# First loads reordered, and the memory attention run by orders of its own, in a two-block transformer kernel on one core

## The edit

In `start_sp` all tiles of x come after chunk 0, and chunks 1 to 3 after them; POOL waits for tile 7 of x to land before it issues the decay table; ACT splits chunk 2 before the sine instead of after it. In the memory attention the first half of the values moves behind the last "o" tile, the second half into the attention as filler, and xq 4 too is now inside it. `xa_steps` lists the steps of the three engines with costs and needs, and `in_time` (taken out of the last stage's planner, which keeps its orders) sets the order on each engine. The turned probabilities get places of their own (`xaT`), since the normalized memory in `ya` lives longer. Scores take banks 2 and 3, turns 0 and 1, outputs 4 and 5, fillers 7 and 6. The number of products, splits and bytes is the same.

```diff
@@ -146,6 +146,29 @@
+def in_time(tasks, behind, shared=lambda e, step, orders: []):
+
+    todo = {e: [(n, step, took, after) for n, (of, step, took, after) in enumerate(tasks) if of == e]
+            for e in ("PE", "ACT", "DVE")}
+    free, end, orders = dict.fromkeys(todo, 0.0), {}, {e: [] for e in todo}
+    while any(todo.values()):
+        best = None
+        for e, waiting in todo.items():
+            for task in waiting:
+                n, step, took, after = task
+                after = after + shared(e, step, orders)
+                if all(t in end for t in after):
+                    at = max([free[e]] + [end[t] + (0.2 if t[0] != e or e == "DVE" else 0.0) for t in after])
+                    if best is None or (at, n + behind(e, step)) < best[0:2] or at == best[0] and e != best[2]:
+                        if best is None or at < best[0] or e == best[2]:
+                            best = at, n + behind(e, step), e, task
+        at, _, e, task = best
+        todo[e].remove(task)
+        orders[e].append(task[1])
+        free[e] = end[e, task[1]] = at + task[2]
+    return orders
@@ -571,9 +594,9 @@
         sp.e.dma_start(par[:], A["params"]).then_inc(*params_in.says("params", by=16))
         for m in range(8):
             sp.e.dma_start(x[:, m, :], A["x"][m]).then_inc(*x_in[m].says(("x", "in", m), by=16))
-            if m in (0, 4):
-                weights_sp(m // 4, m // 4 + 1)
-        weights_sp(2, 4)
+            if m == 0:
+                weights_sp(0, 1)
+        weights_sp(1, 4)
@@ -748,6 +771,7 @@
         split_hi(2)
         for m in range(8):
             square("n0", m, x[:, m, :], L, None, True, slots)
+        split_hi(3)
@@ -965,6 +989,7 @@
     def hyena_pool():
         pool.e.dma_start(zf, A["zf"]).then_inc(*zf_in.says("zf", by=16))
         pool.e.dma_start(w12, A["w12"]).then_inc(*w12_in.says("w12", by=16))
+        pool.wait_ge(("x", "in", 7))
@@ -1878,18 +1903,64 @@
-    XA_BANKS = [(0, 1, 2), (0, 1, 2), (0, 1, 2), (4, 5, 6)]
-    XA_O = [3, 3, 3, 7]
-
-    def xa_order(part):
-        weave(part("attend", 0), part("queries", 5), 15, 16)
-        weave(part("attend", 1), part("queries", 7), 15, 8)
-        weave(part("attend", 2), part("attend", 3), 1, 1)
+    xaT_at = [[(y01_at, sums_at), (y01_at + 2048, sums_at + 2048)],
+              [(t_at + 3 * 4 * LK, t_at + 4 * 4 * LK), (t_at + 5 * 4 * LK, a3.at)]]
+    xaT = [[Pair(*(sb(f"xaT{z}{kc}{i}", [128, L], F32R, at)[:] for i, at in enumerate(xaT_at[z][kc]))) for kc in range(2)]
+           for z in range(2)]
+
+    FILL = [("xq", 4), ("xq", 5), ("xq", 6), ("xq", 7), ("v", 1)]
+
+    def xa_steps():
+        tasks, last = [], {}
+
+        def add(e, step, cost, *after, line=None):
+            before = last.get((e, line))
+            tasks.append((e, step, cost, [t for t in after if t is not None] + ([before] if line and before else [])))
+            last[e, line] = e, step
+
+        for what, m in FILL:
+            for k in range(8):
+                step = (what, m, k)
+                add("PE", step, 0.7 if what == "xq" else 1.4, line="fill")
+                if k == 0 or what == "v" and k % 2 == 0:
+                    add("ACT", ("chunk", m, k), 1.05, ("PE", step), line="chunk")
+                    add("DVE", ("chunk", m, k), 1.15, ("ACT", ("chunk", m, k)), line="chunk")
+            if what == "v":
+                for tt in range(2):
+                    add("ACT", ("v hi", tt), 0.6, ("PE", (what, m, 7)))
+                    add("DVE", ("v lo", tt), 0.65, ("ACT", ("v hi", tt)))
+        for m in range(8):
+            add("DVE", ("scaled", m), 0.65, ("PE", ("xq", m, 7)) if ("xq", m) in FILL else None,
+                ("DVE", ("lo", m - 3)) if m > 2 else None, line="scaled")
+            add("ACT", ("hi", m), 0.65, ("DVE", ("scaled", m)))
+            add("DVE", ("lo", m), 0.7, ("ACT", ("hi", m)), line="lo")
+        for hd in range(4):
+            for j in range(4):
+                n = 4 * hd + j - len(XA_S)
+                add("PE", ("S", hd, j), 0.75, ("DVE", ("lo", 2 * hd)), ("DVE", ("lo", 2 * hd + 1)),
+                    ("ACT", ("exp", n // 4, n % 4)) if n >= 0 else None, line="S")
+                add("DVE", ("max", hd, j), 0.55, ("PE", ("S", hd, j)),
+                    ("DVE", ("over", hd - 2, 3)) if hd > 1 else None, line="max")
+                add("ACT", ("exp", hd, j), 0.65, ("DVE", ("max", hd, j)), ("PE", ("turn", hd - 2)) if hd > 1 else None, line="exp")
+                add("DVE", ("over", hd, j), 0.5, ("ACT", ("exp", hd, j)), line="over")
+            add("PE", ("turn", hd), 1.1, *(("DVE", ("over", hd, j)) for j in range(4)),
+                ("DVE", ("t lo", hd - 1, 1)) if hd else None, line="turn")
+            for kc in range(2):
+                add("ACT", ("t hi", hd, kc), 0.55, ("PE", ("turn", hd)), ("PE", ("O", hd - 2, 1)) if hd > 1 else None)
+                add("DVE", ("t lo", hd, kc), 0.65, ("ACT", ("t hi", hd, kc)))
+            for c in range(2):
+                n = 2 * hd + c - len(XA_O)
+                add("PE", ("O", hd, c), 1.4, ("DVE", ("t lo", hd, 1)), ("DVE", ("v lo", 1)) if hd > 1 else None,
+                    ("DVE", ("o lo", n // 2, n % 2)) if n >= 0 else None, line="O")
+                add("ACT", ("o hi", hd, c), 0.6, ("PE", ("O", hd, c)))
+                add("DVE", ("o lo", hd, c), 0.65, ("ACT", ("o hi", hd, c)))
+        return in_time(tasks, lambda e, step: 1000 if step[0] in ("xq", "v", "chunk") else -20 if step[0] in ("S", "max", "exp") else 0)
 
     BESIDE = [("o", 0), ("o", 1), ("o", 2), ("k", 0), ("k", 1), ("o", 3), ("k", 2), ("k", 3), ("o", 4), ("k", 4),
-              ("k", 5), ("o", 5), ("k", 6), ("k", 7), ("o", 6), ("v", 0), ("o", 7)]
+              ("k", 5), ("o", 5), ("k", 6), ("k", 7), ("o", 6), ("o", 7)]
+    XA_S, XA_T, XA_O, XA_FILL = (2, 3), (0, 1), (4, 5), (7, 6)
+    XA_BY = xa_steps()
...
+        def first_values(quarters):
+
+            for q in quarters:
+                n = chunk_pe("xa_wv")
+                for k in range(2):
+                    last = value_step(0, n, q, k)
+                last.then_inc(*products.says(over(n), ("done", ("v2", 0)) if q == 3 else None))
+
         for t, m in BESIDE:
             if t == "o":
                 tile(bank(("r1", m), main), oblocks, 8, lambda k: mg[:, k, :], ("r1", m), lambda k: ("mg", k))
-            elif t == "k":
+            else:
                 pe.wait_ge(("mn", 7))
                 tile(bank(("k", m), main)[:, 0:256], kblocks, 8, lambda k: mn[:, k, :], ("k", m))
-            else:
-                half_values(0, range(4))
         total_of_tokens("r1", bank(("sum", "r1"), rings["seven"]))
-        half_values(1, (0,))
+        for tt in range(2):
+            bank(("v2", 0, tt), main)
+        first_values((0,))
         spread_tokens("r1", bank(("spread", "r1"), rings["seven"]))
-        half_values(1, (1, 2, 3))
+        first_values((1, 2, 3))
         blocks = Blocks("xa_wq", 64)
 
-        xq_banks = Ring(place, [bank_at["k", 7], bank_at["v2", 0, 0], bank_at["v2", 0, 1], bank_at["r1", 6], bank_at["r1", 7]])
+        xq_banks = Ring(place, [bank_at["k", 6], bank_at["k", 7], bank_at["r1", 5], bank_at["r1", 6]])
 
...
-        for m in (3, 4):
-            tile(bank(("xq", m), xq_banks), blocks, 8, hk, ("xq", m), lambda k: ("h", "n2", k))
-            if m == 3:
-                spread_tokens("n2", bank(("spread", "n2"), rings["seven"]))
+        tile(bank(("xq", 3), xq_banks), blocks, 8, hk, ("xq", 3), lambda k: ("h", "n2", k))
+        spread_tokens("n2", bank(("spread", "n2"), rings["seven"]))
+        fill, bS, bT, bO = (Ring(place, banks) for banks in (XA_FILL, XA_S, XA_T, XA_O))
+        chunk = {}
...
+        def values(i, n):
+            q, k = n // 2, n % 2
+            if n == 0:
+                for tt in range(2):
+                    bank(("v2", i, tt), fill)
+            if k == 0:
+                chunk["v"] = chunk_pe("xa_wv")
...
+        for what, *of in XA_BY["PE"]:
+            do[what](*of)```

SP's issues at the start, before: `x` is the input by tiles, `raw` the weight buffers.

```order
L571 DMA par<-in_params 128x435
L573 DMA x<-in_x 128x512
L586 DMA raw_53<-in_w_hy 128x1024
L573 DMA x<-in_x 128x512 x4
L586 DMA raw_54<-in_w_hy 128x1024
L573 DMA x<-in_x 128x512 x3
L586 DMA raw_55<-in_w_hy 128x1024
```

More of the change, by code:

```diff
@@ L2067, in xa_act @@
+        for what, *of in XA_BY["ACT"]:
+            if what == "chunk":
+                chunk_act()
+            elif what == "hi":
+                query_hi(*of)
+            elif what == "v hi":
+                value_hi(1, *of)
+            elif what == "exp":
+                exponential(*of)
+            elif what == "t hi":
+                turned_hi(*of)
+            else:
+                output_hi(*of)
         f = Follow(chunk_act)
@@ new lines, in output_lo @@
+        def output_lo(hd, c):
+            d = XQ[:, 2 * hd + c, :]
+            dve.wait_ge(("xo hi", 2 * hd + c))
```

(25 more changed lines are left out.)

293 lines of the change are left out of this document (96 added, 197 removed).

## What the kernel has to compute

```python
h = rms_norm(x, g[0])
proj = h @ w_in[l]
...
x = x + rms_norm(merged @ w_out[l], g[1])
h = rms_norm(x, g[2])
...
q = (h @ wq).reshape(B, L, XA_HEADS, XA_HEAD_DIM)
km, vm = jnp.split(mem_n @ wkv, 2, axis=-1)
s = jnp.einsum('bshd,bmhd->bhsm', q, km).astype(jnp.float32) * (XA_HEAD_DIM ** -0.5)
p = jax.nn.softmax(s, axis=-1).astype(h.dtype)
o = jnp.einsum('bhsm,bmhd->bshd', p, vm).reshape(B, L, D_MODEL)
return o @ wo
```

## Baseline

| | |
|---|---|
| median of 3 runs | 1836.74 us (1835.95 to 1837.08) |
| the profiled execution's own time | 1838.23 us |
| its span | 1836.2 us, 25585 instructions |
| busy PE / DVE / ACT / POOL | 1762.5 / 1231.5 / 825.5 / 347.6 us |
| mean granted clock of TensorE | 0.982 |

### Its profile

How to read it: one execution, slowest core, us unless ns; L and a number is a source line. 1 busy time by engine, 2 the same in 40 slices (tenths; PEclk the granted TensorE clock), 3 DMA queues, 4 the chain that set the end, 5 groups by cost and what they waited for, 6 DMA issues and landing times.

```text
span 1836.2 us, 25585 instructions
## 1 busy us (share of the span) xinstructions
PE 1762.5 (96%) x10137; PEld 1475.7 (80%) x10137; DVE 1231.5 (67%) x1970; ACT 825.5 (45%) x1436; POOL 347.6 (19%) x295
## 2 busy tenths in 40 slices
PE   7999999999999999889999999999989999999998
PEld 5778877779998877778888888787757789999788
DVE  6788755579885365455877752276457569887996
ACT  4443244445444453343444442245457645555433
POOL 2004501021101140042111110050010022332302
PEclk9999999999999999989999999999998999999999
DMA  5222232235654431122233333232221155775653
GB/s 195 82 81 93 91 103 81 69 109 154 152 144 162 146 109 54 35 69 89 95 92 96 100 97 99 90 118 70 77 93 33 47 161 137 186 185 148 199 134 98
DMA packets 64950, 200.71 MB, mean 109 GB/s; under 512 B 7674, under 2 KB 10362, under 8 KB 64704
## 3 DMA queue, kind: packets, MB, share of 16 engines
q1 hardware_dynamic: 49824, 164.08, 27.7%
q0 software_dynamic: 14432, 34.48, 8.7%
q10 hardware_dynamic: 576, 0.52, 0.1%
HBM read 192.77 MB, written 6.29 MB: 108 GB/s over the span
## 4 chain that ended last, share of the span: by engine, by line
PE 80%; DVE 10%; issue 4%; ACT 3%; POOL 2%; DMA 1%; SPq 0%; DVEq 0%; POOLq 0%; ACTq 0%
PE ps L416 25%; PE ps L418 24%; PE ps L417 24%; PE ps L421 3%; DVE ws_l L352 1%; PE ps L3909 1%; ACT ws_h L344 1%; POOL sums L464 1%; PE ps L3926 1%; POOL x L1867 1%; DMA x<-in_x 1%; DVE fb_l L2934 0%; DVE tmp L862 0%; PE ps L1117 0%; ACT P L4037 0%
## 5 line engine op out<-in xcount | busy, mean ns | idle before, releaser
L352 DVE TENSOR_TENSOR ws_l<-raw,ws_h 128x1024 fp32r<-128x1024 f32 x216 | 301.4, 1402 | 272.5 <-ACT ws_h L344 272.2
L416 PE MATMUL ps<-h_h,ws_h 128*128 128x512 f32 (+2 forms) x1140 | 444.2, 390 | 21.3 <-DVE h_l L595 10.3
L417 PE MATMUL ps<-h_l,ws_h 128*128 128x512 f32 (+2 forms) x1140 | 433.6, 380 | 0.0
L418 PE MATMUL ps<-h_h,ws_l 128*128 128x512 f32 (+2 forms) x1140 | 433.1, 380 | 0.0
L344 ACT ACTIVATE ws_h<-raw 128x1024 fp32r<-128x1024 f32 x216 | 226.1, 1052 | 237.8 <-PE ps L418 233.1
L416 PEld LDWEIGHTS ps<-h_h,ws_h 128*128 128x128 f32 x1140 | 216.9, 190 | 76.9 <-issue 15.1
L418 PEld LDWEIGHTS ps<-h_h,ws_l 128*128 128x128 f32 x1140 | 217.1, 190 | 42.7
L417 PEld LDWEIGHTS ps<-h_l,ws_h 128*128 128x128 f32 x1140 | 217.4, 191 | 38.9
L416 PE MATMUL ps<-fb_h,ws_h 128*128 128x256 f32 x572 | 160.6, 281 | 1.6 <-DVE tmp L3068 1.4
L418 PE MATMUL ps<-fb_h,ws_l 128*128 128x256 f32 x572 | 160.5, 281 | 0.0
L417 PE MATMUL ps<-fb_l,ws_h 128*128 128x256 f32 x572 | 159.9, 279 | 0.0
(11 more groups left out here) (560 smaller groups left out, 3605.5 us busy)
## 6 DMA issues: line engine op xcount, KB each, us to landing
raw<-in_ffn_up SPq DMA_DIRECT2D x88, 512.0 KB, 3.6
raw<-in_w_merge SPq DMA_DIRECT2D x36, 512.0 KB, 4.4
raw<-in_ffn_down SPq DMA_DIRECT2D x22, 512.0 KB, 3.5
raw<-in_w_down SPq DMA_DIRECT2D x22, 512.0 KB, 4.3
raw<-in_w_hy SPq DMA_DIRECT2D x12, 512.0 KB, 3.8
raw<-in_w_sc SPq DMA_DIRECT2D x12, 512.0 KB, 3.5
s<-in_ffn_up SPq DMA_DIRECT2D x17, 256.0 KB, 4.0
s<-in_ffn_up POOLq DMA_DIRECT2D x17, 256.0 KB, 5.5
```

The costliest lines, as they stand in the source:

```text
L352: dve.e.tensor_tensor(w.lo, raw[n % NRAW][:], w.hi, ALU.subtract).then_inc(*lo_made.says(("lo", n)))
L416: pe.e.matmul(o, a.hi, b.hi, start=start, stop=False, skip_group_check=True)
L417: pe.e.matmul(o, a.hi, b.lo, start=False, stop=False, skip_group_check=True)
L418: return pe.e.matmul(o, a.lo, b.hi, start=False, stop=stop, skip_group_check=True)
```

## Measured

The kernel now needs 0.72% less time.

The changed kernel takes **1821.93 us** (median of 6 runs, 1820.98 to 1824.67). Six runs of the kernel before, beside it, have a median of 1836.35 (1832.21 to 1837.08). The ratio is 0.9928, with an interval of 0.9915 to 0.9940: faster by 0.72%, which is 13.2 us, or 14.4 by the medians. The profiled execution took 1821.63 us, 16.6 less than the profiled one of before, with a span of 1819.5. The profiled execution of before (1838.23) is slower than all six runs beside the changed kernel, so the 16.6 flatters the change; by the interval of the ratio it is 11.0 to 15.6 us.

The account below looks back on a forecast made before the run. PE was taken as the bound, gains coming only from its waits and slow stretches: 4.4 us at the start plus 8.5 in the attention, 12.9 off 1838.23, and 1.5 lower for the median, 1823.8 us; range 1818.5 to 1830.0.

Parts of the forecast that it names:

- term of 4.4: Program start: gain of 4.4 us, set by POOL's sums ending earlier; low end 1.5, high end 6.
- its 8.5: Memory attention: gain of 8.5 us, from 75.7 to 67.2; 10.1 with no slow stretch, 6.2 with two.
- Chunk 0: Start: without the table's megabyte ahead, the first chunk lands 3.0 us sooner and PE starts at 8.7.
- Rival 1: Start: latency sets chunk 0's landing, so it comes no sooner; only 1.5 us gained there, 1826.7 us; chance 0.14.
- POOL's chain: Start: turn 1 on DVE ends at 19.5, POOL's sums at 29.5 instead of 33.87; this sets the gain.
- Early split: Start: splitting chunk 2 before the sine has it ready at 21.7 and removes DVE's wait of 1.65 us.
- The values' move and the inside of the attention: Attention: values moved in as filler at no cost where they left; waits fall from 8.9 to 4.2 us.
- Rival 2: Attention: planned order fails, turns still wait 1.3 us each, only 3.3 us gained there, 1829.0 us; chance 0.13.
- The clock in the attention: Attention: one slow-clock stretch of 8 matmuls, 1.6 us, remains against 3.9 us lost before.
- Rival 3: Attention: PE's clock stays lower; 100 slow matmuls give 1843.8 us; chance 0.08 together with the decay-table rival.
- The late table: Start: the decay table, issued later, still lands 35 us before it is read and costs nothing.
- Rival 4: Start: decay table held up past 66 us costs time, 1846 us at 75; chance 0.08 together with the slower-clock rival.

Follow-up runs that it names:

- the late table alone: Kernel before with only POOL's wait added, so the decay table is issued after the last tile of x; 1831.68 us in a single execution.
- the repeat: The changed kernel measured once more, unchanged; 1821.42 us (6 runs), ratio 0.9926 to the kernel before.
- the attention alone: Changed kernel with the old start put back, so only the new attention remains; 1824.89 us (5 runs), ratio 0.9950.
- the version with the tail filled: Changed kernel, values' second accumulator in bank 4, four xa_wo steps ahead of O of head 2; 1820.29 us (0.9917), measured again 1816.69 us (0.9899).
- the banks swapped: Changed kernel with the fillers' two banks in the other order, so xq 4 takes bank 6; 1823.29 us (4 runs), ratio 0.9938.
- chunk 0 first: Changed kernel with chunk 0 issued ahead of tile 0 of x; PE's first product at 10.91 us, its sums ready at 31.50; no total time given.
- the value bank: Changed kernel with only the values' second accumulator moved to bank 4; 1821.71 us in one execution.
- SP's order with it: Kernel before with POOL's wait and all of x ahead of chunk 1, chunk 2 still split after the sine; 1835.10 us in a single execution.
- the whole start: Kernel before with the change's three edits of the start and the old attention; 1831.28 us (11 runs), ratio 0.9985.
- the new orders without the fillers: Changed kernel with both halves of the values where they stood before and only query tiles 4 to 7 as fillers; 1828.20 us, ratio 0.9961.

## Looking back

### Why the prediction was right

The median was forecast at 1823.8 (1818.5 to 1830.0) and is 1821.9. Against its own profiled execution the gain was forecast at 12.9 us and is 16.6. The mechanisms held, and the sizes of the terms did not all hold. The forecast of 12.9 has 2.3 us of clock in it (3.9 lost before, 1.6 after), so clock-free it is 10.6, 4.4 at the start and 6.2 in the attention. Measured, clock-free, it is 12.6, of which 8.0 are the attention's, and the clock gave 4.1 more. About half of the difference is thus clock, and half are gaps and waits in the attention that came out smaller than I took them.

Two errors lay against each other. By the runs the start is worth 2.8 us (1.1 to 4.2), so its term of 4.4 was too large; the attention is worth 9.2 (6.6 to 11.7), and its 8.5 fits. The median was taken 1.5 us below the profiled execution, as before; after the change it is 0.3 above it. That 12.9 lies inside the 11.0 to 15.6 of the ratio is in part luck.

- **Chunk 0.** Right in kind, too large in size. "I take 3.0 us": it came 2.25 us sooner in the first execution and 1.4 with the late table alone, and against the other execution with the old start (8.40) it is 1.3 and 0.45. The first product was forecast at 8.7; in the ten executions with this order of issues it stands between 9.45 and 10.48. The Trainium skill's section "Queues, rings and completion order" ("DMA: Bandwidth & Descriptors"), by which each transfer engine goes round-robin between the queues that it has work for, speaks, as an estimate, for about 3 us; the traces agree in direction and show between a tenth and three quarters of it. Rival 1 (the chunk lands no sooner) is out in kind: the old start has it at 8.40 and 9.33, the eleven executions with the late table and chunk 0 behind tile 0 between 7.08 and 8.11. With so few, its size is not known to better than 1 us. The step that was too large is this one: that all of the table's 3.0 us at the full rate come off chunk 0.
- **POOL's chain.** Right in kind: forecast from 19.5 to 29.5, measured 19.72 to 30.13 (10.41 us instead of 10.02), and PE waits 0.54 us for it. That it hit 19.5 although PE started 0.75 later than forecast is because DVE's part of this chain hangs on x and chunk 1, which came as forecast (15.31 against 15.1). The term of 4.4 us measured 3.75 at the sums, and 1.3 us less than that in the repeat, where chunk 0 was there 0.9 us later and the sums came at 31.58. POOL's sums ended at 33.87 and 32.97 with the old start and between 30.13 and 31.44 with the new order of issues: the first pair of executions flatters the term.
- **Early split.** Wrong in its use, at no cost: the forecast removed "DVE's wait of 1.65 us", and it is gone, but 1.5 us of other waits took its place. The wait was slack, as the run without the split shows. The sum didn't rest on it, since POOL's chain was named as the one that sets the gain.
- **The values' move and the inside of the attention.** Right. The forecast was waits of 0.95, 0.9 and 2.05 us, and 0.69, 0.83 and 2.01 were measured, at the three places named; 0.3 for score banks, and none. The forecast counts 20 slow matmuls before, of which the timeline has 17, 0.6 us less. With 2 us of short gaps forecast and 1.2 measured (64.1 less 59.4 of work and 3.5 of waits), the stretch without slow clock was forecast at 65.6 and is 64.1. The mis-sized terms are gaps and small waits, 1.5 us together. Rival 2 (the order doesn't hold) is out: no turn waits.
- **The clock in the attention.** "I take one such stretch of 8 matmuls, 1.6 us": there was none in the first execution, in the attention alone, without the early split, in the repeat or in the version with the tail filled. There was one of 6 to 8 with the banks swapped, with chunk 0 first and with the value bank. The forecast's 1.6 was thus possible, not wrong in kind. Of the 11.3 us gained, 3.3 are 17 slow matmuls that before has and after lacks, 4.3 the order and 3.7 the fillers. The late table has 15 in the old attention, SP's order with it 17, the whole start 8; the new orders without the fillers have 7. So the old attention has 8 to 17 in four executions, 14 on the mean, and the new one with its fillers 0 to 8 in nine, 2 on the mean: that the new one loses less to the clock, some 2.3 us less and not always 3.3, is shown. That it comes from the missing waits is argued and not shown. Rival 3 (slower by the clock) is out.
- **The late table.** Rival 4 is out: issued at 12.06, the table landed in 8.4 us, against 8.7 before, and DVE first reads it 30 us later (its line and the starts of its 16 readings):

```profile
L886 DVE TENSOR_TENSOR tmp<-ps,dec x16: 682/685/687, 52.1 to 105.2; 128x512 f32<-128x512 f32 x16
```

  The Trainium skill's "SBUF: two separate sides" ("SBUF — State Buffer"), by which GpSimd can't write descriptors while DVE runs in a two-port mode, was taken to make it late by a few microseconds, on the ground that DVE's operations are under 1 us each. No run shows a delay, with DVE at work from 9.3 to 20.8; but whether any of these operations ran in such a mode no row says, so this run doesn't test the rule. And DVE's half of a chunk takes 1.23 us, not under 1.

### What to carry to other kernels

Before adding bandwidth or buffers at a program's start, list what is in flight ahead of the first product and when each is first read: one megabyte that nobody read for 45 us was most of this start. An idle engine is worth filling with independent work that had stood elsewhere under cover it didn't need, and the last heads of such a stretch need it most; keep some for them. When a wait is taken away by a bank or an earlier split, look who waits next before counting it: 0.69 us became 0.42 elsewhere, and 1.65 us of a non-critical engine was worth nothing, while another bank for the values and work put in front of O of head 2 took 3.1 us off the stretch. One pair of profiled executions is one draw: the start looked like 5.3 us in the first pair, and is 2.8 by its runs.

### What the runs showed that I had not expected

The stretches at the lower clock are not only a property of the kernel. The changed kernel's first execution had them at 10, 66, 650, 796 and 1178 us (9, 13, 12, 7 and 8 matmuls); its repeat had those and one more at 34 (7). Others come at 672 or 737 in kernels that differ by a line. A stretch is 5 to 13 matmuls, 1 to 2.5 us. In the second block's attention, from 1381 to 1401, the first execution with the tail filled lost 3.0 us against the changed kernel (the same matmuls 1.6 us later at first and 4.6 at the end, with a clock of 0.50 against 0.76 in the window 1380:1400), as much as the whole start is worth. Nine runs of the kernel before on one chip spread from 1829.1 to 1841.4 us. A single time of this kernel can't rank two variants that differ by less than that.

The same program also didn't get its first chunk at the same time: with one order of issues ACT could split it between 7.08 and 8.11 us, and all behind it moved along. DVE's half of a chunk takes 1.2 us by itself and 2.2 beside POOL's additions (4.45 us for two in the earlier trace rows). POOL's six additions took 10.02 to 10.06 us in the five executions in which DVE stood idle beside them for 1.65 us before chunk 2, and 10.39 to 10.82 in the nine with the early split. Leaving out the early split alone brings the 10.05 back, so it is what makes POOL slower; by which way the two engines hold each other up was not tried.
